# Moving the buffers of two fused fp32 transformer blocks to chosen remainders of 512 bytes in SBUF

**Trace summary.** The page is one execution under the profiler, slowest core; times in us unless marked ns, Lnnn a source line. Parts: engine busy times, 40 slices in busy tenths (PEclk is TensorE's granted clock), DMA queues, the critical chain, the costliest instruction groups (busy, mean ns, idle before and its releaser), DMA issues.

```text
span 863.5 us, 12403 instructions
## 1 busy us (share of the span) xinstructions
PE 829.6 (96%) x4602; PEld 672.5 (78%) x4602; DVE 545.3 (63%) x954; ACT 461.4 (53%) x871; POOL 44.7 (5%) x55
## 2 busy tenths in 40 slices
PE   4899999989999999999999999999999999999996
PEld 2797856768888887778888888887666788888885
DVE  2364177668887767557666666587566576666652
ACT  4563154566545554456555554566766565555541
POOL 1000000000000000000000000049000000000000
PEclk9999999999999999999999999999999999999999
DMA  9976458517987764238666654185123286665501
GB/s 352 384 301 216 181 186 303 220 49 240 322 273 237 220 195 148 96 125 280 208 208 202 198 186 162 38 331 180 29 84 115 95 274 216 200 210 195 171 2 49
DMA packets 45099, 165.76 MB, mean 192 GB/s; under 512 B 4976, under 2 KB 5104, under 8 KB 44784
## 3 DMA queue, kind: packets, MB, share of 16 engines
q1 hardware_dynamic: 45040, 164.98, 56.5%
HBM read 163.91 MB, written 1.05 MB: 191 GB/s over the span
## 4 chain that ended last, share of the span: by engine, by line
PE 74%; DVE 2%; issue 1%; ACT 1%; POOL 0%; ACTq 0%; DVEq 0%
PE ps L1437 23%; PE ps L1439 12%; PE ps L1455 12%; PE ps L1457 11%; PE ps L1459 11%; PE ps L1661 1%; PE ps L1686 1%; PE ps L1735 1%; PE ps L1705 1%; PE ps L1663 0%; PE ps L1894 0%; DVE sc L1113 0%; ACT PT L506 0%; DVE T L1176 0%; DVE sc L1122 0%
## 5 line engine op out<-in xcount | busy, mean ns | idle before, releaser
L929 DVE TENSOR_TENSOR lo<-raw,hi 128x1024 fp32r<-128x1024 f32 (+2 forms) x247 | 293.8, 1217 | 119.1 <-ACT hi L494 118.9
L1437 PE MATMUL ps<-T,hi 128*128 128x512 f32 x864 | 305.9, 395 | 1.4 <-issue 1.4
L494 ACT ACTIVATE hi<-raw 128x1024 fp32r<-128x1024 f32 (+2 forms) x247 | 249.7, 1044 | 18.9 <-DMA raw<-in_w_in_k 5.9
L1439 PE MATMUL ps<-T,lo 128*128 128x256 f32 x864 | 242.8, 281 | 0.0
L1437 PEld LDWEIGHTS ps<-T,hi 128*128 128x128 f32 x864 | 162.3, 188 | 39.9 <-issue 2.2
L1455 PE MATMUL ps<-hi,T 128*128 128x512 f32 (+2 forms) x524 | 177.3, 397 | 1.7 <-DVE T L1126 0.9
L1457 PE MATMUL ps<-lo,T 128*128 128x512 f32 (+2 forms) x524 | 173.9, 391 | 0.0
L1459 PE MATMUL ps<-hi,T 128*128 128x512 f32 (+2 forms) x524 | 173.6, 390 | 0.0
L1439 PEld LDWEIGHTS ps<-T,lo 128*128 128x128 f32 x864 | 163.1, 189 | 2.5
L1459 PEld LDWEIGHTS ps<-hi,T 128*128 128x128 f32 x524 | 98.3, 188 | 21.5
L1457 PEld LDWEIGHTS ps<-lo,T 128*128 128x128 f32 x524 | 98.4, 188 | 21.0
(11 more groups left out here) (201 smaller groups left out, 717.8 us busy)
## 6 DMA issues: line engine op xcount, KB each, us to landing
raw<-in_ffn_down SPq DMA_DIRECT2D x44, 512.0 KB, 3.6
raw<-in_w_mod_p SPq DMA_DIRECT2D x40, 512.0 KB, 5.4
raw<-in_ffn_gate SPq DMA_DIRECT2D x40, 512.0 KB, 4.4
raw<-in_ffn_up SPq DMA_DIRECT2D x40, 512.0 KB, 4.2
raw<-in_w_mlp_out SPq DMA_DIRECT2D x32, 512.0 KB, 4.6
raw<-in_w_mlp_in SPq DMA_DIRECT2D x28, 512.0 KB, 4.4
raw<-in_w_out SPq DMA_DIRECT2D x16, 512.0 KB, 5.1
raw<-in_w_in_q SPq DMA_DIRECT2D x8, 512.0 KB, 5.7
```

The costliest lines, as they stand in the source:

```text
L494: e.activation(HI[SLOT[h]][:, 0:w], raw[n % RAW][:, 0:w], ACT.Copy).then_inc(s_hi, 1)
L929: e.tensor_tensor(LO[SLOT[h]][:, 0:w], raw[n % RAW][:, 0:w], HI[SLOT[h]][:, 0:w], ALU.subtract).then_inc(s_lo, 1)
L1437: e.matmul(o, a[:, k * P:(k + 1) * P], T[:, :, k, 0:L], start=(k == 0), stop=(k == KT - 1), skip_group_check=True)
L1439: m = e.matmul(o[:, 0], b[:, k * P:(k + 1) * P], T[:, 0, k, 0:L], start=False, stop=(k == KT - 1), skip_group_check=True)
```

**Timings so far.**

| what | before |
|---|---|
| time, median of 3 runs | 869.81 us (869.13 to 873.93) |
| profiled execution: its own time, its span | 865.35 us, 863.5 us |
| PE (matmul) busy | 829.6 us, 96% of the span |
| PEld (weight load) busy | 672.5 us, 78% |
| DVE (VectorE) busy | 545.3 us, 63% |
| ACT (ScalarE) busy | 461.4 us, 53% |
| share of PE in the chain that ended last | 74% |
| granted TensorE clock over the span | 0.996 of full speed |
| from HBM | 163.91 MB, 191 GB/s over the span |

**Task.**

```python
def first_block(x, c, ctx, c_ctx, ...):
    mod_x, mod_c = silu(c) @ w_mod + b_mod, silu(c_ctx) @ w_mod + b_mod      # six vectors each
    h_x, h_c = modulate(x, g_pre_mix, sh1, sc1), modulate(ctx, g_pre_mix, csh1, csc1)
    u_x, q_x, k_x, v_x = project(h_x, w_in)      # 4 x 512 columns: u, q, k, v
    _, _, k_c, v_c = project(h_c, w_in)
    attn_x = neighbourhood_attention(q_x, k_x, v_x, k_c, v_c, rpb)
    mix_x = concat([pool_mixer(u_x, pool_w, pool_scale), attn_x]) @ w_out
    x = x + gt1 * rmsnorm(mix_x, g_post_mix)
    y_x = square(relu(modulate(x, g_pre_mlp, sh2, sc2) @ w_mlp_in)) @ w_mlp_out   # 1024 -> 4096 -> 1024
    return x + gt2 * rmsnorm(y_x, g_post_mlp)

def second_block(x, ...):
    x = x + 0.5 * swiglu(rmsnorm(x, ffn1_norm), ffn1_w_gate, ffn1_w_up, ffn1_w_down)  # 1024 -> 2816 -> 1024
    proj = rmsnorm(x, mix_norm) @ w_in
    out_a = chunked_relbias_attention(...)       # 8 heads of 64
    out_b = mla_attention(...)                   # 8 heads, low-rank q and kv
    x = x + concat([out_a, out_b]) @ w_out
    x = x + 0.5 * swiglu(rmsnorm(x, ffn2_norm), ffn2_w_gate, ffn2_w_up, ffn2_w_down)
    return rmsnorm(x, final_norm)
```

**Patch.**

`T` is taken apart into `X` (x's rows) and `Hd` (context or inner rows), each with the hi and lo part of a block side by side. `cols`, `T` and `st` are now the last buffers, so that `sc`, `PT`, `big` and with it the four further places start on multiples of 512 bytes. `cols` is padded by 16 floats and `X` starts 288 bytes past a multiple; `Hd` follows 4152 floats later, on a multiple. `wstat_both` therefore reads 512 consecutive elements of `X` where it read two runs of 256; the key projection (`wstat` with two row groups) reads two runs of 256 where it read one of 512. One scratch of 256 floats moves from `st` to the end of `arena`, whose memset is dropped. The sequence of instructions on each engine is otherwise the same.

```diff
         x = sb("x", [P, 2, D])
         arena = sb("arena", [P, 4096 + 256])
-        T = sb("T", [P, 2, KT, 512], F32R)
-        Th, Tl = T[:, 0], T[:, 1]
         G1 = sb("G1", [P, D])
         G2 = sb("G2", [P, D])
         gp = sb("gp", [P, D])
-        cols = sb("cols", [P, NCOLS])
         sc = [sb(f"sc{i}", [P, 512]) for i in range(3)]
         PT = [sb(f"PT{i}", [P, 4, L]) for i in range(2)]
         big_at = nc.sbuf_base
         big = sb("big", [P, 11776])
-        st = sb("st", [P, 1152])
+        cols = sb("cols", [P, NCOLS + 16])[:, 0:NCOLS]
+
+
+        HD = 4096 + 56
+        T = sb("T", [P, HD + 4096], F32R)
+        X, Hd = (T[:, a:a + 4096].rearrange("p (k s w) -> p k s w", k=KT, s=2) for a in (0, HD))
+        Xh, Xl, Hh, Hl = (u[:, :, n, :] for u in (X, Hd) for n in range(2))
+        st = sb("st", [P, 880])
...
-        rab = [stat(256).rearrange("p (h d) -> p h d", h=8), stat(256).rearrange("p (h d) -> p h d", h=8)]
+        rab = [u.rearrange("p (h d) -> p h d", h=8) for u in (stat(256), arena[:, 4096:4352])]
...
         def xt(k, off, i):
-            return (Th[:, k, off + i * P:off + (i + 1) * P], Tl[:, k, off + i * P:off + (i + 1) * P])
+            here = slice(i * P, (i + 1) * P)
+            return (Hh[:, k, here], Hl[:, k, here]) if off else (Xh[:, k, here], Xl[:, k, here])
...
-                e.activation(Th[:, f % 8, L:], fbuf[f % 4], ACT.Copy).then_inc(s_ha, 1)
+                e.activation(Hh[:, f % 8, :], fbuf[f % 4], ACT.Copy).then_inc(s_ha, 1)
...
-            e.memset(arena[:, 4096:4352], 0.0).then_inc(s_const, 1)
...
-            def wstat_k(h, bank, c0, c1, k):
+            def wstat_k(h, bank, rows, k):
 
                 a, b = HI[SLOT[h]][:, k * P:(k + 1) * P], LO[SLOT[h]][:, k * P:(k + 1) * P]
-                o = ps[bank][:, 0:c1 - c0]
-                e.matmul(o, a, Th[:, k, c0:c1], start=(k == 0), stop=False)
-                e.matmul(o, a, Tl[:, k, c0:c1], start=False, stop=False)
-                return e.matmul(o, b, Th[:, k, c0:c1], start=False, stop=(k == KT - 1))
...
+                u = [bass.AP(tensor=T, offset=k * 512 + n * L, ap=[T[:, :].ap[0], [HD, rows], [1, L]]) for n in range(2)]
+                o = ps[bank][:, 0:rows * L].rearrange("p (r w) -> p r w", r=rows)
+                e.matmul(o, a, u[0], start=(k == 0), stop=False)
+                e.matmul(o, a, u[1], start=False, stop=False)
+                return e.matmul(o, b, u[0], start=False, stop=(k == KT - 1))
...
             def wstat_both(h, bank):
 
 
                 a, b = split_ready(h)
-                o = ps[bank][:, :].rearrange("p (s w) -> p s w", s=2)
+                o = ps[bank][:, :]
                 for k in range(KT):
-                    e.matmul(o, a[:, k * P:(k + 1) * P], T[:, :, k, 0:L], start=(k == 0), stop=(k == KT - 1),
+                    e.matmul(o, a[:, k * P:(k + 1) * P], X[:, k].rearrange("p s w -> p (s w)"), start=(k == 0), stop=(k == KT - 1),
                              skip_group_check=True)
-                    m = e.matmul(o[:, 0], b[:, k * P:(k + 1) * P], T[:, 0, k, 0:L], start=False, stop=(k == KT - 1),
+                    m = e.matmul(o[:, 0:L], b[:, k * P:(k + 1) * P], Xh[:, k, :], start=False, stop=(k == KT - 1),
                                  skip_group_check=True)
                 m.then_inc(s_used, 1)
```

More of the change, by code:

```diff
@@ L135, in stat @@
             stat_at[0] += n
-            assert stat_at[0] <= 1152
+            assert stat_at[0] <= 880
             return st[:, a:a + n]
@@ L555, in first_turned @@
                     e.wait_ge(s_xTa, 8 * c + k + 1)
-                    e.activation(Th[:, k, sl], xT[:, k, sl], ACT.Copy).then_inc(s_Th1, 1)
+                    e.activation((Xh, Hh)[c][:, k, :], xT[:, k, sl], ACT.Copy).then_inc(s_Th1, 1)
             first_norm(0)
@@ L594, in _ @@
                     e.wait_ge(s_pTl, g - 1)
-                e.activation(Th[:, g, L:], ps[6 + g % 2][:, g // 2 * L:(g // 2 + 1) * L], ACT.Copy,
+                e.activation(Hh[:, g, :], ps[6 + g % 2][:, g // 2 * L:(g // 2 + 1) * L], ACT.Copy,
                              scale=col("pool_scale", g, g + 1)).then_inc(s_pTh, 1)
@@ L606, in near_attention @@
                         e.wait_ge(s_npv, m + 1)
-                        e.activation(by_rows(Th[:, 4 + hp, L:])[:, :, 32 * i:32 * i + 32],
+                        e.activation(by_rows(Hh[:, 4 + hp, :])[:, :, 32 * i:32 * i + 32],
                                      by_columns(ps[6][:, m % 4 * P:m % 4 * P + P]), ACT.Copy).then_inc(s_noh, 1)
@@ L643, in attention @@
                         e.wait_ge(s_pv, n - 2)
-                        e.activation(Th[:, pair, L:], ps[OUT][:, pair % 2 * L:(pair % 2 + 1) * L], ACT.Copy).then_inc(s_hdh, 1)
+                        e.activation(Hh[:, pair, :], ps[OUT][:, pair % 2 * L:(pair % 2 + 1) * L], ACT.Copy).then_inc(s_hdh, 1)
                     if n < STEPS:
@@ L677, in turned @@
                         e.wait_ge(s_tp, t_n(b, i, k))
-                        e.activation(Th[:, k, here], src, ACT.Copy, scale=gain[:, k:k + 1]).then_inc(s_tTh, 1)
+                        e.activation(Xh[:, k, here], src, ACT.Copy, scale=gain[:, k:k + 1]).then_inc(s_tTh, 1)
                     elif k % 2 == 0:
@@ L687, in turned @@
                         e.wait_ge(s_tfd, 4 * i + k // 2 + 1)
-                        e.activation(Th[:, k - 1:k + 1, here], moved_pair(k), ACT.Copy).then_inc(s_tTh, 2)
+                        e.activation(Xh[:, k - 1:k + 1, here], moved_pair(k), ACT.Copy).then_inc(s_tTh, 2)
             def boundary(b):
@@ L720, in rows_turned @@
                     e.wait_ge(s_hrP, at + g + 1)
-                    e.activation(Th[:, 2 * g:2 * g + 2, L:], ps[6 + g][:, :].rearrange("p (f w) -> p f w", f=2),
+                    e.activation(Hh[:, 2 * g:2 * g + 2, :], ps[6 + g][:, :].rearrange("p (f w) -> p f w", f=2),
                                  ACT.Copy).then_inc(s_hra, 1)
@@ L798, in _ @@
                 e.wait_ge(s_lT, c + 1)
-                e.activation(Th[:, c, L:], ps[c][:, 0:L], ACT.Copy, scale=g).then_inc(s_lTh, 1)
+                e.activation(Hh[:, c, :], ps[c][:, 0:L], ACT.Copy, scale=g).then_inc(s_lTh, 1)
             def qk_squares(p, banks, h):
@@ L973, in first_low @@
                     e.wait_ge(s_Th1, 8 * c + k + 1)
-                    e.tensor_tensor(Tl[:, k, sl], xT[:, k, sl], Th[:, k, sl], ALU.subtract).then_inc(s_T1, 1)
+                    e.tensor_tensor((Xl, Hl)[c][:, k, :], xT[:, k, sl], (Xh, Hh)[c][:, k, :], ALU.subtract).then_inc(s_T1, 1)
             first_sum(0)
@@ L1023, in _ @@
                 e.wait_ge(s_pTh, g + 1)
-                e.scalar_tensor_tensor(out=Tl[:, g, L:], in0=ps[6 + g % 2][:, g // 2 * L:(g // 2 + 1) * L],
-                                       scalar=col("pool_scale", g, g + 1), in1=Th[:, g, L:], op0=ALU.mult,
+                e.scalar_tensor_tensor(out=Hl[:, g, :], in0=ps[6 + g % 2][:, g // 2 * L:(g // 2 + 1) * L],
+                                       scalar=col("pool_scale", g, g + 1), in1=Hh[:, g, :], op0=ALU.mult,
                                        op1=ALU.subtract).then_inc(s_pTl, 1)
@@ L1051, in near_attention @@
                         e.wait_ge(s_noh, m + 1)
-                        rows = [by_rows(u[:, 4 + hp, L:])[:, :, 32 * i:32 * i + 32] for u in (Tl, Th)]
+                        rows = [by_rows(u[:, 4 + hp, :])[:, :, 32 * i:32 * i + 32] for u in (Hl, Hh)]
                         e.tensor_tensor(rows[0], by_columns(ps[6][:, m % 4 * P:m % 4 * P + P]), rows[1],
@@ L1125, in attention @@
                         e.wait_ge(s_hdh, pair + 1)
-                        e.tensor_tensor(Tl[:, pair, L:], ps[OUT][:, pair % 2 * L:(pair % 2 + 1) * L], Th[:, pair, L:],
+                        e.tensor_tensor(Hl[:, pair, :], ps[OUT][:, pair % 2 * L:(pair % 2 + 1) * L], Hh[:, pair, :],
                                         ALU.subtract).then_inc(s_hdl, 1)
@@ L1175, in turned @@
                         e.wait_ge(s_tTh, t_n(b, i, k))
-                        e.scalar_tensor_tensor(out=Tl[:, k, here], in0=src, scalar=gain[:, k:k + 1], in1=Th[:, k, here],
+                        e.scalar_tensor_tensor(out=Xl[:, k, here], in0=src, scalar=gain[:, k:k + 1], in1=Xh[:, k, here],
                                                op0=ALU.mult, op1=ALU.subtract).then_inc(s_tTl, 1)
@@ L1186, in turned @@
                             e.wait_ge(s_tTh, t_n(b, i, n))
-                            e.tensor_tensor(Tl[:, n - 1:n + 1, here], moved_pair(n), Th[:, n - 1:n + 1, here],
+                            e.tensor_tensor(Xl[:, n - 1:n + 1, here], moved_pair(n), Xh[:, n - 1:n + 1, here],
                                             ALU.subtract).then_inc(s_tTl, 2)
@@ L1218, in rows_turned @@
                     e.wait_ge(s_hra, at + g + 1)
-                    e.tensor_tensor(Tl[:, 2 * g:2 * g + 2, L:], ps[6 + g][:, :].rearrange("p (f w) -> p f w", f=2),
-                                    Th[:, 2 * g:2 * g + 2, L:], ALU.subtract).then_inc(s_hrd, 1)
```

(24 more changed lines are left out.)

**Forecast.** It took TensorE to bound the kernel. Gains of 2.7, 1.9 and 0.3 us less 1.5 made net 3.4; with 1 us allowed for single-run reads, 869.8 - 4.4 gave 865.4 us, 8 in 10 between 861.0 and 869.5.

**Effect.** Run time stayed within half a per cent, down by 0.47%.

| what | before | after |
|---|---|---|
| time, median of 9 runs on the same chip | 868.48 us (866.93 to 873.93) | 865.16 us (863.10 to 866.07) |
| ratio, 95% interval | | 0.9953 (0.9935 to 0.9972) |
| profiled execution: its own time, its span | 865.35 us, 863.5 us | 864.67 us, 862.8 us |
| PE, DVE, ACT busy | 829.6, 545.3, 461.4 us | 830.9, 544.7, 460.7 us |
| granted TensorE clock over the span | 0.996 | 0.993 |

A forecast was written before the change was run, and what follows sets the result against it.

The forecast's parts named there:

- TensorE bounds the kernel, so cadence is time: Whole kernel: PE is busy for 96% of the span, so nearly all that matmuls gain or lose is on the path.
- Up chunks are faster at a differing remainder, worth 2.7 us: Up chunks, weights stationary: differing remainder faster by 0.045 us a chunk; 60 of 108 chunks, in the ring, gain 2.7 us.
- Down and output chunks in `big` are faster at an equal one, worth 2.2 us: Activations stationary: equal remainder faster by about 0.055 us; 34 down chunks gain 1.9 us, out projections some 0.3.
- Products with x's rows stationary lose 1.5 us: Second projection, row chunks, half of w_in_v: X leaves the chunks' remainder, about 27 chunks lose 0.055 us each, 1.5 us.
- Which case is fast follows from which operand is stationary: All split matmuls: weights stationary, differing remainder faster by 0.045 us a chunk; activations stationary, equal one by about 0.055.
- One run of 512 in place of two of 256: 1 us allowed: Moving operand of an up pair becomes one run of 512 elements; no row prices it, 1 us gain allowed.
- The way to a slower kernel: the speeds come from clashes with what VectorE and ScalarE write: PT and sc join the chunks' remainder, every up and down chunk turns slow: about 874.3 us; slower given 0.09.
- The sum of 4.4 us: Whole kernel: net 3.4 us from remainders plus 1 us allowed for the single run, taken from 869.8 us.

**Why the prediction was right, and where its steps were not.**

The main cause of the gain: the layout sets how fast TensorE's pipelined matmuls follow one another, by the distance, modulo 512 bytes, between the operand that moves and the one that is stationary. Over all split products the starts add up to 698.8 us before and 694.2 us after, 4.6 us less, with 4.1 us (2.4 to 5.6) measured by the ratio 0.9953. With x's rows at the remainder of the chunks again that sum was 698.1 us; with the offsets swapped, so that the chosen distances are wrong for both kinds of chunk, it was 702.9 us and the kernel took 875.25 us against 865.16 (ratio to the kernel before 1.0069 against 0.9953). Nothing but addresses differed among these three.

- *TensorE bounds the kernel, so cadence is time.* Right. PE stayed at 96% of the span, and no wait on DMA or another engine took the gain back.
- *Up chunks are faster at a differing remainder, worth 2.7 us.* Right in direction, too large in size. The 512-column matmuls in the ring fell from 236.0 to 230.1 ns, 3.0 us over 512 of them, but the 256-column ones beside them rose from 116.6 to 118.3 ns, 0.9 us: 2.1 us net.
- *Down and output chunks in `big` are faster at an equal one, worth 2.2 us.* They gave 2.8 us (543 matmuls, 233.2 to 228.1 ns). Chunks in the ring gave another 0.9 us (599 matmuls, 229.4 to 227.9 ns) though their own distance was 0 before and after. That was not foreseen. With x's rows put back at the common remainder these means were 229.3 and 229.5 ns again, so this part comes from X's offset, though the down chunks don't read X: through the up chunks that run just ahead of them. The trace of the kernel before had it already. In its MLP a down chunk in the ring, at distance 0, took 2.72 us behind an up chunk in `big` (from 258.68) and 2.79 us behind one in the ring (from 264.21):

```profile
258.68 0.62 PE L1455 MATMUL ps<-hi,T 128*128 128x512 f32 x2
...
261.40 0.39 PE L1437 MATMUL ps<-T,hi 128*128 128x512 f32 x1
...
264.21 0.64 PE L1455 MATMUL ps<-hi,T 128*128 128x512 f32 x2
...
267.00 0.39 PE L1437 MATMUL ps<-T,hi 128*128 128x512 f32 x1
```

All 8 down chunks of the first kind took 2.73 us, and the 21 of the second 2.75 to 2.79. In the changed kernel all 57 that follow an up chunk without a pause took 2.73 or 2.74.
- *Products with x's rows stationary lose 1.5 us.* Right: 304 matmuls, 229.8 to 234.4 ns, 1.4 us.
- *Which case is fast follows from which operand is stationary.* This is the step that was wrong. The key projection has its weights stationary, as the up chunks do, but moves 512 columns every time; it is fast at distance 0 (228.1 ns) and slower off it (232.2 ns), like the down chunks: 0.4 us lost, unforeseen. The u and q projections, the same instructions in the same order but 256 columns each time, are slow at 0 (119.7 ns) and fast off it (116.8 ns), 0.5 us gained. What the runs support is that the order of widths decides: all of 512 want equal remainders, and runs with 256 in them didn't; no run changed the order itself. For the keys the rows of x alone moved off the common remainder; their split into two runs of 256 cost nothing, since with all at one remainder they took 228.1 ns again.
- *One run of 512 in place of two of 256: 1 us allowed.* It was worth nothing. At equal remainders the old two-run read and the new one-run read both took 236.0 ns, and at differing ones 229.6 and 229.9.
- *The way to a slower kernel: the speeds come from clashes with what VectorE and ScalarE write.* The traces reject it. The change did put PT and sc at the chunks' remainder, and neither kind of chunk took its slow time. In the kernel before, sorted by whether neither, one or both of these engines were busy during a matmul, products with stationary activations had medians of 227, 227 and 227 ns at distance 0 (means 227.7, 228.8 and 229.4), and of 234, 233 and 233 at distance 224: the 6 ns between the two speeds are there whatever the company.

The sum of 4.4 us came out close to 4.6 because the misses cancelled: 0.6 too much for the ups, 1.0 too much for the single run, 1.5 too little for the downs, and the projections nearly even. The time itself, 865.4 forecast and 865.16 measured, owes something to luck as well: it was counted from 869.8 us, the median of three runs, and nine runs put the kernel before at 868.48, so the medians differ by 3.3 us and not by 4.4. The two profiled executions, 863.5 and 862.8 us, hide most of the gain, since the one after had two more stretches at a lowered clock (means of 0.68 and 0.75 over 5 us each) that cost 1.5 us apiece. Nothing on record says that the denser matmuls bring such stretches on: 25 later executions of the kernel before had mean granted clocks of 0.987 to 0.996 (mean 0.991), the nine of the changed kernel 0.989 to 0.999 (mean 0.993). But a higher clock may be a part of the measured difference. Over 64 executions of five layouts a loss of 0.001 in clock went with 0.7 us of time within one layout. Brought to a clock of 0.992 by this slope, which is an estimate, the mean times are 869.1 us for the kernel before, 868.5 with x's rows at the common remainder, 865.4 for the changed kernel and 872.9 with the offsets swapped: the order stays, and the gain is 3.6 us.

What happens inside is argued, not shown. A weight load is recorded alongside nearly every matmul, of 188 ns beside a cadence of 227 to 236, so the moving read and the load of the next weights run at the same time, and a clash between these two reads that comes and goes with their distance would fit all the layouts. The Trainium skill, "TensorE: Matmul & The Clock Gate", section "Step-by-step: what each phase is for", says that the array has two independent SBUF read ports and that loading the next weights takes no read bandwidth from the running matmul. By that rule the load should leave the cadence alone at every address. Here the cadence did depend on the distance to the operand that is loaded, by 6 ns in 230 (236.0 against 230.1) with the same instructions, and the measurement decides; that the ports are where it happens no run here shows.

**What to carry to other kernels.**

When TensorE is busy nearly all the time, read the start-to-start cadence of like matmuls by the buffers they touch; two speeds of one instruction, at 1.00 granted clock, can be an address effect, which a pad of some hundred bytes tests: move the pad and see whether the two speeds change places. Pads then cost nothing but a few bytes, but the best distance has to be found for each pattern of widths: what gained 5 ns for the down chunks lost 6 ns for the up chunks, and aligning everything alone gained nothing (ratio 1.0000). Don't judge a change of half a per cent by one profiled execution of each kernel: two short clock drops were nearly as large as this gain.

**What the runs showed of the hardware that was not expected.**

- Distance 256 was as fast as 0 for runs of 512 columns (227 and 228 ns), while 64 and 128 gave 231 and 192, 320, 384 and 448 gave 232 to 233. Up chunks, too, took as long with hi at 256 as with hi at 0 (350 ns a pair, lo at 0 in both). So what these runs show would fit a period of 256 bytes as well as one of 512.
- Hi and lo of a chunk need not stand at the same remainder. With hi at 192 and lo at 0 a pair of up matmuls took 340 ns at the median, against 346 in the place with hi at 0 and lo at 320, and 350 with hi at 256 and lo at 0. By the means, 340.7 ns is 7.7 below the 348.4 ns (230.1 and 118.3) of the changed kernel; over 864 pairs that is an estimate of 7 us. It leaves out what the down chunks would pay: in that same place their matmuls took 232 ns, hi and lo alike, against 228 in the changed kernel, which over some 1150 is an estimate of 4.6 us. No kernel was built on it.
- The cadence settles over some matmuls, and remembers. After the pause at a block's boundary, with all remainders equal, the first ten or so matmuls came 224 to 236 ns apart and the later ones 226 to 228; lo chunks at distance 0 whose hi chunks stood at 192 were read at 233 ns, not 227.
